# One decoder step on one core: the prompt's block-sparse attention moved between the column chunks of the input projections, value pages in four slots, state copies issued per column tile

## The chip, the core and the metric

The kernel runs on one core of a Trainium2 chip. The core has a matrix engine (TensorE, PE in the rows; PEld is its weight load), a vector engine (VectorE, DVE), a scalar engine (ScalarE, ACT), GpSimd (POOL) and a sync engine (SyncE, SP) that here only issues transfers. Each runs its own list of instructions in order and waits for the others by semaphores. Transfers are issued from SP, ACT and POOL and are carried by 16 DMA engines. The metric is the time of one launch in microseconds of device time; three runs of the kernel before gave 1238.43, 1243.85 and 1244.03 us, median 1243.85.

## The reference

One layer of a decoder for 256 prompt tokens and 8 sample tokens with 2048 past tokens each, model width 1024, all in float32:

```python
h = normalize(x) * (1 + scale1) + shift1            # shift, scale from silu(c) @ w_ada + b_ada
qa, ka, va, qb, kb, vb, ga, gb = split(h @ w_in)     # 3 x 512, 3 x 768, 2 x 1024 columns
# branch A, block-sparse (8 heads): blocks of 256 keys, the 3 best fully past blocks and the own block
oa = softmax(qa @ ka.T / 8 + bias) @ va              # prompt: one block; samples: pages of a K/V cache
# branch B, dilated windows (3 dilations 1, 4, 16 x 4 heads, 128 steps), merged by softmax denominators
ob = merge_dilations(qb, kb, vb, window_states)
mix = (sigmoid(ga) * (oa @ w_proj_a) + sigmoid(gb) * (ob @ w_proj_b)) @ w_out
x = LN1(ALPHA * x + gate1 * mix)
x = LN2(ALPHA * x + gate2 * top2_of_8_in_top1_of_4_experts(normalize(x) * (1 + scale2) + shift2))
# also returned: the new K/V rows, and the window states of 128, 512 and 2048 rows per sample, moved on by one row
```

For the prompt, 256 tokens are one block of branch A, so its attention is plain causal attention over 256 keys. For a sample, 16 pages of 128 keys (and then 16 of values) are read through a page table: 8 samples x 16 pages x 256 KB = 33.6 MB of keys and as much of values. A window state of dilation 16 is 4 MB per sample, so moving the states on is a copy of memory to memory of about 33 MB for dilation 16, 8 MB for dilation 4 and 2 MB for dilation 1.

## The kernel before, in words

The kernel is written engine by engine: each engine's block is a list in the order of the code, loops unrolled but for a few, and nothing reorders it. PSUM has 8 banks; `take` makes PE wait until a bank is free, `done` tells that it is full, `filled` and `freed` are the other engine's side.

Weights come through a ring of six slots of 2 MB in SBUF. Slots 0 to 3 carry, in turn, four tiles of `w_ada`, the twelve tiles of `w_in`, eight more of `w_ada`, and the weights of the projections behind the attention; POOL issues each load when the tile that stood in the slot was used. Slots 4 and 5 carry the key pages (two halves of 8 pages per sample, issued by SP), three key windows of the states, the value pages (half 0 issued by SP, half 1 by POOL, L287), two value windows, and then expert weights. In what follows a page half is 8 pages, 2 MB.

The stages, in order of time:

1. Conditioning and normalization (to 67 us).
2. The twelve column tiles of `h @ w_in`, t = 0 to 11. A column chunk is 128 columns of the result, turned (`win_T`, L378, 8 matmuls of 264 columns). Values (tiles 2, 6 and half of 7) are computed unturned (`win_v`, L388, three chunks of 128, 128 and 8 rows). ACT brings each chunk from PSUM to SBUF, and from tile 7 on through a sigmoid into `gates`. Beside it DVE works on the key pages: it multiplies a page half by the sample's query (L1038) and sums over the head (L1041), 32 instructions on the 16 halves; the next half is loaded into a slot when the sum on it is done. After tile 5 the keys are turned back (L420) and stored; ACT waits there for the first stores before it reuses their buffer.
3. Selection: the scores of the three windows, the ranks of the blocks, the remaining tiles of `w_ada`, the softmax of the samples (272 to 354 us).
4. Attention (354 to 559 us): 24 units in a pipeline over the engines, 16 of branch A (head, query half) and 8 of branch B (each with three dilations): PE multiplies the scores (L500), DVE scales, adds the bias and takes the maximum (L1175, L1180), ACT takes the exponential (L896), DVE normalizes (L1187, L1188), PE turns the weights (L511), ACT copies them, PE multiplies by the values (L522), DVE copies the result. Between units, two of every three steps hold one page half of a sample's values (`sample_values`, L480, 8 matmuls of 512 columns), with the own token's row (L484) and the four columns of the result (L491) behind it. A half's slot is loaded again when PE has read it.
5. The sample's windows, the output projections, LN1, router (559 to 716 us).
6. The experts, 16 pairs, two in the ring at a time (716 to 1184 us), and the end (to 1237 us).

The state copies (L788) are issued by ACT: one of dilation 16 at the end of the selection, three within the attention, the other four and those of dilations 4 and 1 in stage 5.

The lines that set the order around the change, on PE and on DVE:

```python
for n in range(len(units) + 2):                  # PE, stage 4
    if n < len(units):
        scores(n)
    if 1 <= n <= len(units):
        turn_weights(n - 1)
    if n >= 2:
        values(n - 2)
    if n % 3 and n < len(units):
        sample_values(n // 3, n % 3 - 1)
    if n % 3 == 1 and n >= 4:
        sample_columns(n // 3 - 1)
```

Of the kernel before, what the change touches and what calls it, by code (L numbers as in the profile page):

```python
# [22 lines left out]
NB = 8  # L23
# [40 lines left out]
O_TOE, O_SMP, O_ZERO = 0, 4 * VLEN, 4 * VLEN + (NPG + NG) * P  # L64
O_END = O_ZERO + 8


def trunk(nc, x_prompt, x_sample, k_pages, v_pages, page_table, st1, st4, st16, c_prompt, c_sample,
# [5 lines left out]
    with ctx:  # L74
# [55 lines left out]
        kst = [work[:, i * 1280:(i + 1) * 1280] for i in range(2)]  # L130
        hT3 = hT[:, :].rearrange("p (k n) -> p k n", k=KC)
        zT3 = zT[:, :].rearrange("p (c n) -> p c n", n=NT)
        oT3 = qbc[:, 0:6 * NT].rearrange("p (c n) -> p c n", n=NT)
        gates3 = gates[:, :].rearrange("p (c n) -> p c n", n=NT)
        toe_a = hT[:, 0:HA * SEQ].rearrange("p (h k) -> p h k", k=SEQ)
# [10 lines left out]
        pk = [work[:, i * 768:(i + 1) * 768] for i in range(2)]  # L146
        pT = [work[:, 1536 + i * 768:1536 + (i + 1) * 768] for i in range(2)]
# [37 lines left out]
        s_pst, s_vm, s_oa, s_odt, s_vhi, = (sem(n) for n in "s_pst s_vm s_oa s_odt s_vhi".split())  # L185

        s_lg, s_pexp, s_pn, s_pT, s_po, = (sem(n) for n in "s_lg s_pexp s_pn s_pT s_po".split())
# [12 lines left out]
        s_y, s_out, s_st, s_vout, = (sem(n) for n in "s_y s_out s_st s_vout".split())  # L200

        s_dve, s_pool, = (sem(n) for n in "s_dve s_pool".split())
        s_vread = [sem("s_vread0"), sem("s_vread1")]
        s_gat = [sem(f"s_gat{t}") for t in range(3)]
# [28 lines left out]
        for n, name in enumerate(weights):  # L233
            ring_take(name, n % 4)
        for b in range(NB):
# [4 lines left out]
        v_val0 = slot_v[4]  # L240
        for b in range(NB):
            ring_take(("v", b, 0), 4, HPG)
# [15 lines left out]
        def filled(eng, key):  # L258
# [9 lines left out]
        Q_AFTER = {0: (0, 1, 2, 3), 3: (4,), 5: (5,), 6: (6,), 7: (7,)}  # L268
# [3 lines left out]
                [("b", h, qt) for h in range(HB) for qt in range(2)]  # L272

# [8 lines left out]
        def load_pages(eng, cache, b, hh, landed_):  # L282

            for k in range(HPG):
                page = eng.value_load(pt[0:1, bass.ds(b * NPG + (hh * HPG + k), 1)], min_val=0, max_val=cache.shape[1] - 1)
                src = cache[0, bass.ds(page, 1)].rearrange("o t h d -> (o t) (h d)")
                eng.dma_start(ring[:, 4 + hh, k * AW:(k + 1) * AW], src).then_inc(landed_, 16)  # L287
# [5 lines left out]
        def _(pe):  # L293
# [88 lines left out]
            def win_v(w, c0, n):  # L382

                for t, (t0, tn) in enumerate(TT):
                    bk = take(("v", c0, t), acc[0] % 2)
                    acc[0] += 1
                    for k in range(KC):
                        i = mm(bk[0:tn, 0:n], hT3[:, k, t0:t0 + tn], w[:, k, 0:n], start=(k == 0), stop=(k == KC - 1))  # L388
                    done(("v", c0, t), i)
                return i  # L390
# [1312 lines left out]
```

## Time and profile before

| | us |
|---|---|
| median of three runs | 1243.85 |
| lowest and highest of them | 1238.43 and 1244.03 |
| the profiled execution | 1238.67 |
| its span, first to last instruction | 1237.0 |

Of the span PE is busy 910.7 us (74%), its weight load 496.4 (40%), DVE 355.7 (29%), ACT 182.8 (15%) and POOL 118.1 (10%); the transfers are 396.28 MB. These shares are means over stages with different limits: in the experts' stage the DMA engines are busy throughout, in the column tiles PE is, in the attention neither is. So the stages are read one by one, each by what ends the waits in it. The mean granted clock of TensorE is 0.846 of full speed (2.4 GHz; the other level is 1.2 GHz, 0.5 in the rows).

### The profile page before, as it was taken

Reading aid. Unit: us, or ns where it says so; the run is one execution under the profiler, and the core shown is the slowest. Engines: PE = TensorE matmul, PEld = TensorE weight load, DVE = VectorE, ACT = ScalarE, POOL = GpSimd, SP = SyncE. Lnnn points to the kernel's source line nnn. Section 1 sums busy time; section 2 is a strip of 40 time slices with the busy share of each in tenths; the row PEclk is TensorE's granted clock in tenths of the full one; section 3 lists DMA queues with packets and bytes.
Section 4 is the critical chain, followed back from the end, with each engine's and each line's share of the span. In section 5 each row is a group of like instructions: output and inputs, shape, how many; then the busy total and the mean of one; then the engine's idle time right before and its main releaser. Section 6 shows DMA issues by size and latency. Waiting matters only on the chain.

```text
span 1237.0 us, 13516 instructions
## 1 busy us (share of the span) xinstructions
PE 910.7 (74%) x4562; PEld 496.4 (40%) x4562; DVE 355.7 (29%) x539; ACT 182.8 (15%) x431; POOL 118.1 (10%) x169
## 2 busy tenths in 40 slices
PE   2799979987536774779993378887777878787850
PEld 2575855876422332444872343322232323322310
DVE  2027757774421221231336411000000000000008
ACT  1310121112120111120002221111011111111110
POOL 2010000010111211112000100000000000000020
PEclk9589989997765565689995579999999999999995
DMA  9946897794995776667999739999999999999931
GB/s 325 387 160 217 309 339 265 268 321 163 380 382 190 222 243 227 231 210 245 364 367 360 312 149 425 426 422 425 425 426 427 426 424 427 425 425 426 425 153 71
DMA packets 81882, 396.28 MB, mean 320 GB/s; under 512 B 9763, under 2 KB 17336, under 8 KB 64633
## 3 DMA queue, kind: packets, MB, share of 16 engines
q1 hardware_dynamic: 53330, 263.40, 54.0%
q0 software_dynamic: 25168, 85.91, 19.7%
q10 hardware_dynamic: 3344, 46.44, 10.2%
q8 instruction: 25, 0.41, 0.1%
q14 instruction: 15, 0.12, 0.0%
HBM read 387.82 MB, written 58.10 MB: 360 GB/s over the span
## 4 chain that ended last, share of the span: by engine, by line
PE 48%; DMA 34%; DVE 8%; issue 4%; ACT 3%; SPq 1%; POOL 1%; ACTq 1%; POOLq 0%; DVEq 0%
DMA ring<-in_w_exp_up_dram 24%; PE bank L673 11%; PE bank L378 11%; PE bank L388 4%; DMA ring<-in_cache_v_pages_dram 4%; DMA ring<-in_w_ada_dram 4%; PE bank L480 3%; PE bank L588 2%; PE bank L522 2%; PE bank L500 2%; PE bank L575 1%; PE bank L433 1%; PE bank L511 1%; PE bank L550 1%; PE bank L553 1%
## 5 line engine op out<-in xcount | busy, mean ns | idle before, releaser
L673 PE MATMUL bank<-ring,hT 128*64 128x512 f32 x1024 | 248.2, 640 | 41.7 <-DMA ring<-in_w_exp_up_dram 39.2
L673 PEld LDWEIGHTS bank<-ring,hT 128*64 128x64 f32 x1024 | 94.5, 146 | 194.0 <-issue 193.5
L1402 DVE TENSOR_TENSOR hT<-hT,bank 128x256 f32<-128x256 f32 x32 | 19.3, 602 | 414.6 <-ACT hT L973 414.6
L691 PE MATMUL bank<-ring,hT 128*64 128x512 f32 x512 | 116.9, 597 | 19.4 <-DVE hT L1405 19.4
L378 PE MATMUL bank<-hT,ring 128*128 128x264 f32 x576 | 131.1, 390 | 0.0
L378 PEld LDWEIGHTS bank<-hT,ring 128*128 128x128 f32 x576 | 110.1, 192 | 21.4 <-issue 2.6
L1038 DVE TENSOR_TENSOR ring<-ring,qbc 128x4096 f32<-128x4096 f32 x16 | 70.8, 4423 | 110.9 <-ACTq L718 64.0
L710 ACT ACTIVATE work<-bank 128x512 f32<-128x512 f32 (+6 forms) x97 | 41.5, 436 | 227.4 <-PE bank L691 142.5
L1530 POOL DMA_INDIRECT expert_rows<-work,ridx x32 | 31.1, 971 | 460.5 <-ACT work L710 352.4
L1041 DVE TENSOR_REDUCE S<-ring 128x4096 f32 x16 | 70.7, 4420 | 2.3 <-DVE ring L1038 0.2
L691 PEld LDWEIGHTS bank<-ring,hT 128*64 128x64 f32 x512 | 40.4, 136 | 75.4 <-issue 75.4
L480 PE MATMUL bank<-ring 128*32 128x512 f32 x256 | 48.6, 900 | 29.0 <-DMA ring<-in_cache_v_pages_dram 29.0
L388 PE MATMUL bank<-ring,hT 128*128 128x512 f32 (+3 forms) x144 | 53.8, 533 | 0.0
L327 PE MATMUL bank<-ring,cT 128*32 128x128 f32 x768 | 33.9, 350 | 26.2 <-DMA ring<-in_w_ada_dram 25.8
L973 ACT ACTIVATE hT<-bank 128x256 f32<-128x256 f32 x32 | 12.3, 384 | 256.8 <-PE bank L673 256.8
L287 POOL DMA_DIRECT2D ring<-in_cache_v_pages_dram x64 | 34.5, 539 | 158.0 <-issue 158.0
L511 PE MATMUL bank<-cst,work 128*128 128x128 f32 x60 | 18.7, 400 | 37.2 <-DVE work L1188 35.1
L327 PEld LDWEIGHTS bank<-ring,cT 128*32 128x32 f32 x768 | 29.2, 143 | 31.3 <-DMA ring<-in_w_ada_dram 16.1
L680 PE MATMUL bank<-cst,hT 128*128 128x128 f32 x64 | 14.0, 300 | 35.6 <-DVE hT L1402 35.6
L896 ACT ACTIVATE work<-work,stat 128x128 f32<-128x128 f32 (+3 forms) x24 | 13.5, 561 | 150.9 <-DVE stat L1180 150.9
L388 PEld LDWEIGHTS bank<-ring,hT 128*128 128x128 f32 (+1 forms) x144 | 22.7, 161 | 29.2 <-issue 26.5
L710 ACT ACTIVATE zT<-bank 128x264 f32<-128x264 f32 (+1 forms) x22 | 9.0, 410 | 156.1 <-DVEq L996 90.8
(296 smaller groups left out, 827.5 us busy)
## 6 DMA issues: line engine op xcount, KB each, us to landing
ring<-in_w_exp_up_dram SPq DMA_DIRECT2D x32, 2048.0 KB, 21.8
ring<-in_w_exp_down_dram SPq DMA_DIRECT2D x32, 2048.0 KB, 21.6
ring<-in_w_exp_gate_dram SPq DMA_DIRECT2D x32, 2048.0 KB, 17.4
ring<-in_cache_k_pages_dram SPq DMA_DIRECT2D x128, 256.0 KB, 4.2
out_dram<-in_state_dil_kv_dram ACTq DMA_DIRECT2D x8, 4064.0 KB
ring<-in_w_ada_dram POOLq DMA_DIRECT2D x12, 2048.0 KB, 13.2
ring<-in_w_in_dram POOLq DMA_DIRECT2D x11, 2048.0 KB, 12.2
ring<-in_cache_v_pages_dram SPq DMA_DIRECT2D x64, 256.0 KB, 3.0
```

The source lines that it names most:

```text
L287: eng.dma_start(ring[:, 4 + hh, k * AW:(k + 1) * AW], src).then_inc(landed_, 16)
L327: i = mm(bk[32 * j:32 * j + 32, 0:P], cT[:, k * 9:k * 9 + 32], w[:, k, j * P:(j + 1) * P], start=(k == 0), stop=(k == KC - 1))
L378: i = mm(bk[:, 0:NT], w[:, k, j * P:(j + 1) * P], hT3[:, k, :], start=(k == 0), stop=(k == KC - 1))
L388: i = mm(bk[0:tn, 0:n], hT3[:, k, t0:t0 + tn], w[:, k, 0:n], start=(k == 0), stop=(k == KC - 1))
L480: i = mm(bk[32 * j:32 * j + 32, :], pst[b % 2][:, 32 * q:32 * q + 32], vt[:, k, :], start=(q == 0), stop=(q == 3 and j > 0))
L511: i = tr(bk[:, kt * P:(kt + 1) * P], pk[n % 2][:, c:c + P], ident)
L673: i = mm(side(2, half).rearrange("p (m n) -> p m n", m=2), xT[s][:, k, :], w[:, :, k, half * 256:(half + 1) * 256], start=(k == 0), stop=( ...
L691: i = mm(side(4, half), aT[:, a:a + SLOT], w[:, f, half * 512:(half + 1) * 512], start=(f == 0), stop=(f == FC - 1))
L710: return A(out, in_, ACT.Copy)
L1038: V.tensor_tensor(k3, k3, qbc[:, bb * AW:(bb + 1) * AW].unsqueeze(1).to_broadcast([P, HPG, AW]), ALU.mult).then_inc(s_kmul, 1)
L1041: V.tensor_reduce(S[:, bass.ds(n * (HPG * HA), HPG * HA)], kt.rearrange("p (m d) -> p m d", d=HD), AX.X, ALU.add).then_inc(s_kred, 1)
L1530: pool.indirect_dma_start(out=ys_d[:, :], out_offset=bass.IndirectOffsetOnAxis(ap=ridx[:, u:u + 1], axis=0), in_=yrow[u], in_offset=None, ...
```

## The change

The 16 units of branch A leave stage 4 and are done in stage 2, in 20 steps between the column chunks of the tiles 2 to 7 (the table `STEPS`). A step n on PE is the scores of unit n, the turned weights of unit n - 3 and the values of unit n - 4; ACT takes the exponential of unit n - 1 there, copies the turned weights of n - 3 and, in DVE's place, the result of n - 4. On DVE a unit's two parts stand between the single instructions of the key pages. The units of A have four buffers for the weights, and banks 4 to 7; their results go to the rows of `zT` where the queries were. The bias table of A is loaded before the tiles instead of behind them, into `gates`, and the turned keys of the prompt's two tiles are stored after tile 5, those of the samples after tile 6; before the first gate is written (column `GA`, in tile 7) ACT waits for the stores that use that buffer.

In stage 4 the 8 units of B are left, each with both page halves of one sample. The value pages have four slots (`VSLOT`): samples 0, 2, 4, 6 in slots 4 and 5, samples 1, 3, 5, 7 in slots 2 and 3. The two tiles of `w_out`, which had slots 2 and 3 at that time, are loaded behind the last value pages.

The eight copies of dilation 16 are issued by ACT after each of the tiles 4 to 11; those of dilations 4 and 1 by SP behind the first six loads of expert weights, in runs of at most 16384 bytes.

```diff
+        NUA, NUB = 2 * HA, 2 * HB
+        STEPS = {2: (0, 1, 2), 3: (3, 4, 5, 6), 4: (7, 8, 9, 10), 5: (11, 12, 13, 14), 6: (15, 16, 17), 7: (18, 19)}
...
+            def prompt_a(n):
+
+                if n == 0:
+                    pe.wait_ge(s_z, 8)
+                if n < NUA:
+                    scores(n)
+                if 3 <= n < NUA + 3:
+                    turn_weights(n - 3)
+                if n == 4:
+                    pe.wait_ge(s_vrow, 3)
+                if 4 <= n < NUA + 4:
+                    values(n - 4)
...
                 if t in V_TILES:
-                    i = win_v(w, *V_TILES[t])
+                    for tt in range(3):
+                        i = win_v(w, *V_TILES[t], tt)
+                        if steps:
+                            prompt_a(steps.pop(0))
                 for j in range(V_TILES[t][1] // P if t in V_TILES else 0, width // P):
                     i = win_T(w, 4 * t + j, j)
+                    if steps:
+                        prompt_a(steps.pop(0))
...
-            for n in range(len(units) + 2):
...
+            for m in range(NUB + 2):
+                if m < NUB:
+                    scores(NUA + m)
+                if 1 <= m <= NUB:
+                    turn_weights(NUA + m - 1)
+                if m < NB:
+                    sample_values(m, 0)
+                if m >= 2:
+                    values(NUA + m - 2)
+                if m < NB:
+                    sample_values(m, 1)
+                if 1 <= m <= NB:
+                    sample_columns(m - 1)
...
+                        if c == GA:
+                            act.wait_ge(s_kout[0], 8 * 16)
                         freed(("z", c), A(gates3[:, c - GA, :], bk[:, 0:NT], ACT.Sigmoid))
...
+                if t >= 4:
+                    n = (P * DIL[2] - 1) // 16 * 16 * 512
+                    src = st16[0, t - 4].rearrange("w a h d -> (w a h d)")[512:512 + n]
+                    dst = d16s[0, t - 4].rearrange("w a h d -> (w a h d)")[0:n]
+                    act.dma_start(dst.rearrange("(a m) -> a m", a=16), src.rearrange("(a m) -> a m", a=16)).then_inc(s_stb, 16)
...
+            for n in range(4):
+                page_scores(n)
+            for n in range(NUA + 2):
+                if 2 <= n:
+                    norm(n - 2)
+                if n < NUA:
+                    logits(n)
+                page_scores(4 + n)
+            for n in range(NUA + 6, 4 * NB):
+                page_scores(n)
...
-            load_pages(pool, v_pages, 0, 1, s_vhi)
-            with pool.Fori(1, NB) as b:
-                pool.wait_ge(s_vread[1], b)
-                pool.sem_inc(s_pool, 1)
-                load_pages(pool, v_pages, b, 1, s_vhi)
-
-            pool.wait_ge(s_po, len(units))
+            load_pages(pool, v_pages, 0, 1, VSLOT[1], v_full[1])
+            filled(pool, last_use[("ada", 11)])
+            load_pages(pool, v_pages, 1, 1, VSLOT[3], v_full[3])
+            with pool.Fori(1, NB // 2) as i:
+                for odd in range(2):
+                    pool.wait_ge(s_vread[1], 2 * i + (odd - 1))
+                    pool.sem_inc(s_pool, 1)
+                    load_pages(pool, v_pages, 2 * i + odd, 1, VSLOT[2 * odd + 1], v_full[2 * odd + 1])
+
+            pool.wait_ge(s_vread[0], NB)
+            load_w(("wo", 0))
+            pool.wait_ge(s_vread[1], NB)
+            load_w(("wo", 1))
```

Here `page_scores(n)` is one of the 32 instructions on the key pages, the multiplication of a half for even n and its sum for odd n.

Three places where the order of instructions differs follow. The first is PE at tiles 2 and 3; `ring` is the weight tile, `hT` the normalized tokens, `zT` the turned result of the columns, `cst` an identity matrix. Before:

```order
L388 MATMUL bank<-ring,hT 128x512 x16
L388 MATMUL bank<-ring,hT 8x512 x8
L378 MATMUL bank<-hT,ring 128x264 x32
L411 MATMUL bank<-cst,zT 128x128 x4
L378 MATMUL bank<-hT,ring 128x264 x64
```

And PE at the same place now, from the first chunk of tile 2 to the third of tile 3:

```order
L401 MATMUL bank<-ring,hT 128x512 x8
L414 MATMUL bank<-zT 128x128
L401 MATMUL bank<-ring,hT 128x512 x8
L414 MATMUL bank<-zT 128x256
L401 MATMUL bank<-ring,hT 8x512 x8
L414 MATMUL bank<-zT 128x128
L391 MATMUL bank<-hT,ring 128x264 x8
L414 MATMUL bank<-zT 128x256
L425 MATMUL bank<-cst,work 128x128
L391 MATMUL bank<-hT,ring 128x264 x8
L414 MATMUL bank<-zT 128x128
L425 MATMUL bank<-cst,work 128x128 x2
```

Behind every chunk of 8 matmuls there is now the score of one unit (L414) and, from the fourth step on, the turning of the weights of another (L425), which waits for DVE. The second place is DVE on the key pages of the second sample; `S` are the page scores, `qbc` the query, spread over the partitions. Before, where the two instructions on a half follow each other:

```order
L1038 TENSOR_TENSOR ring<-ring,qbc 128x4096
L1040 REGISTER_ALU
L1041 ISA
L1041 TENSOR_REDUCE S<-ring 128x64
L1032 REGISTER_ALU
L1036 REGISTER_ALU
```

And DVE there now; `stat` are a unit's maximum and sum:

```order
L1086 TENSOR_TENSOR ring<-ring,qbc 128x4096
L1110 SCALAR_TENSOR_TENSOR work<-bank,gates 128x256
L1115 TENSOR_REDUCE stat<-work 128x1
L1090 TENSOR_REDUCE S<-ring 128x64
L1123 RECIPROCAL stat<-stat 128x1
L1124 TENSOR_SCALAR work<-work,stat 128x128
L1110 SCALAR_TENSOR_TENSOR work<-bank,gates 128x128
L1115 TENSOR_REDUCE stat<-work 128x1
```

Between the multiplication and the sum of a page half now stand the normalization of one unit and the scores of the next but one. The third place is PE in the attention, at two units of branch B (`work` their weights, `v` the prompt's values). Before:

```order
L500 MATMUL bank<-zT 128x128 x3
L511 MATMUL bank<-cst,work 128x128 x6
L522 MATMUL bank<-work,v 64x128 x3
L480 MATMUL bank<-ring 32x512 x8
L491 MATMUL bank<-rinv,ring 128x1 x4
L500 MATMUL bank<-zT 128x256 x3
```

And PE now, one unit with all that stands between its scores and the next unit's:

```order
L414 MATMUL bank<-zT 128x128 x3
L425 MATMUL bank<-cst,work 128x128 x6
L551 MATMUL bank<-ring 32x512 x8
L436 MATMUL bank<-work,v 64x128 x3
L551 MATMUL bank<-ring 32x512 x8
L555 MATMUL bank<-v,ring 8x512
L562 MATMUL bank<-rinv,ring 128x1 x4
L414 MATMUL bank<-zT 128x256 x3
```

A step now holds two page halves (L551) in place of one or none, the first of them between the turned weights and the values.

## Rows read from the trace of the kernel before

**Rows 1.** The page's head.

```profile
span 1237.0 us, 13516 instructions
```

**Rows 2.** Busy time by stage: stretch, length, busy us (count) per engine, PEclk, DMA share, GB/s.

```profile
122.00:167.00 45.00, 45.00 (x210) 38.45 (x210) 28.28 (x7) 5.88 (x14) 3.16 (x4) 1.00 0.91 324
180.00:272.00 92.00, 92.00 (x371) 66.01 (x372) 67.55 (x17) 11.54 (x26) 4.46 (x5) 0.98 0.81 276
122.00:354.00 232.00, 189.96 (x1268) 146.65 (x1268) 146.72 (x74) 43.50 (x121) 21.40 (x29) 0.89 0.84 301
354.00:559.00 205.00, 137.40 (x596) 62.78 (x595) 49.30 (x152) 30.77 (x102) 30.37 (x57) 0.65 0.71 235
772.00:1184.00 412.00, 325.69 (x1374) 121.93 (x1376) 30.55 (x84) 53.62 (x90) 26.15 (x28) 0.95 1.01 424
```

**Rows 3.** The chain of waits, column tiles and projections: start, us, what.

```profile
171.22 6.57 DMA out_dram<-v
...
222.04 49.86 PE bank L378 x224
...
611.82 28.76 PE bank L588 x128
```

**Rows 4.** DVE's timeline on the key pages: start, us, instruction [idle before <-releaser].

```profile
110.66 4.42 DVE L1038 TENSOR_TENSOR ring<-ring,qbc 128x4096 f32<-128x4096 f32 x1 [7.31 <-DMA ring<-in_cache_k_pages_dram]
115.22 4.42 DVE L1041 TENSOR_REDUCE S<-ring 128x4096 f32 x1
...
255.21 4.42 DVE L1038 TENSOR_TENSOR ring<-ring,qbc 128x4096 f32<-128x4096 f32 x1 [1.01 <-DMA ring<-in_cache_k_pages_dram]
...
271.38 4.42 DVE L1041 TENSOR_REDUCE S<-ring 128x4096 f32 x1
```

**Rows 5.** DVE's timeline on units of branch A.

```profile
354.83 0.29 DVE L1180 TENSOR_REDUCE stat<-work 128x1 f32<-128x128 f32 x1
355.28 0.42 DVE L1175 SCALAR_TENSOR_TENSOR work<-bank,hT 128x256 f32<-128x256 f32 x1 [0.17 <-PE bank L500]
355.74 0.42 DVE L1180 TENSOR_REDUCE stat<-work 128x1 f32<-128x256 f32 x1
...
361.57 0.15 DVE L1187 RECIPROCAL stat<-stat 128x1 f32<-128x1 f32 x1
361.76 0.35 DVE L1188 TENSOR_SCALAR work<-work,stat 128x256 f32<-128x256 f32 x1
```

**Rows 6.** PE's timeline in the attention.

```profile
410.14 3.64 PE L480 MATMUL bank<-ring 128*32 128x512 f32 x16
...
526.17 1.13 PE L500 MATMUL bank<-zT 64*128 64x256 f32 x4
...
534.10 0.81 PE L500 MATMUL bank<-zT 64*128 64x128 f32 x4
...
540.39 2.28 PE L480 MATMUL bank<-ring 128*32 128x512 f32 x16
542.60 1.05 PE L491 MATMUL bank<-rinv,ring 128*128 128x1 f32 x8
543.59 1.13 PE L500 MATMUL bank<-zT 64*128 64x256 f32 x4
...
553.35 1.02 PE L484 MATMUL bank<-v,ring 8*8 8x512 f32 x2
...
555.65 2.18 PE L522 MATMUL bank<-work,v 128*64 128x128 f32 x18
```

**Rows 7.** A state copy in the attention: its issue on ACT.

```profile
457.37 0.54 ACTq L788 DMA_DIRECT2D out_dram<-in_state_dil_kv_dram  x1
```

**Rows 8.** Busy time in the stretch behind that issue.

```profile
457.00:482.00 25.00, 9.52 (x37) 3.88 (x35) 4.12 (x13) 2.63 (x9) 4.30 (x8) 0.57 0.92 323
```

**Rows 9.** POOL's timeline, its last page issue of the half that lands there.

```profile
470.20 0.54 POOL L287 DMA_DIRECT2D ring<-in_cache_v_pages_dram  x1 [0.69 <-issue]
```

**Rows 10.** PE's timeline, its wait for that half.

```profile
482.57 3.64 PE L480 MATMUL bank<-ring 128*32 128x512 f32 x16 [13.13 <-DMA ring<-in_cache_v_pages_dram]
```

More of the change, by code:

```diff
@@ L380, in win_T, with win_v @@
                 return i
[L382 to L389, printed above, removed]
+            def win_v(w, c0, n, t):
+                t0, tn = TT[t]
+                bk = take(("v", c0, t), acc[0] % 2)
+                acc[0] += 1
+                for k in range(KC):
+                    i = mm(bk[0:tn, 0:n], hT3[:, k, t0:t0 + tn], w[:, k, 0:n], start=(k == 0), stop=(k == KC - 1))
+                done(("v", c0, t), i)
                 return i
@@ L394, in spread, with scores @@
                 return zT3[:, row, SEQ + b:SEQ + b + 1].to_broadcast([P, P])
+            def scores(n):
+                u = units[n]
+                nk = P * (u[2] + 1)
+                for gi, (qr, kr, par, _) in enumerate(heads(u)):
+                    bk = take(("sc", n, gi), 4 + (n + gi) % 2)
+                    done(("sc", n, gi), mm(bk[:, 0:nk], zT3[par * HD:(par + 1) * HD, qr, u[2] * P:(u[2] + 1) * P],
+                                           zT3[par * HD:(par + 1) * HD, kr, 0:nk], start=True, stop=True))
@@ new lines, in turn_weights @@
+            def turn_weights(n):
+                u = units[n]
+                nk = P * (u[2] + 1)
+                pe.wait_ge(s_pn, n + 1)
+                for gi in range(len(heads(u))):
+                    bk = take(("pt", n, gi), 6 if n < NUA else 2 + (n + gi) % 2)
+                    for kt in range(u[2] + 1):
+                        c = gi * nk + kt * P
+                        i = tr(bk[:, kt * P:(kt + 1) * P], weights_of(n)[:, c:c + P], ident)
+                    done(("pt", n, gi), i)
@@ new lines, in values @@
+            def values(n):
+                u = units[n]
+                hh = heads(u)
+                pe.wait_ge(s_pT, n + 1)
+                bk = take(("po", n), 7 if n < NUA else n % 2)
+                par = u[1] % 2
+                for gi, (_, _, _, vc) in enumerate(hh):
+                    for kt in range(u[2] + 1):
+                        i = mm(bk[par * HD:(par + 1) * HD, 0:P], v[:, kt, vc:vc + HD],
+                               turned_of(n)[:, gi * SEQ + kt * P:gi * SEQ + (kt + 1) * P],
+                               start=(gi == 0 and kt == 0), stop=(gi == len(hh) - 1 and kt == u[2]))
+                done(("po", n), i)
@@ new lines, in prompt_a, with turn_keys @@
+            def prompt_a(n):
[9 more added lines that the diff above has]
+                    values(n - 4)
+            def turn_keys(tt):
+                t0, tn = TT[tt]
+                for n, (r0, rn, _) in enumerate(KT):
+                    bk = take(("kt", tt, n), 2 + (tt * 3 + n) % 2)
+                    for j in range(rn):
+                        i = tr(bk[0:tn, j * P:(j + 1) * P], zT3[:, r0 + j, t0:t0 + tn], ident)
+                    done(("kt", tt, n), i)
```

407 lines of the change are left out of this document (199 added, 208 removed).

## The prediction, made before the changed kernel ran

> **What bounds the kernel now.** I read the page's head for the span, then busy time by stage, then the chain of waits, and last the timelines of DVE and PE in the two stages that the change touches. The span is 1237.0 us [rows 1]; the profiled execution took 1238.67 us, 1.67 more, and my sum is made against it. It lies at the low end of the three runs (1238.43 to 1244.03), whose median is 0.4% above it; half a per cent, 6 us, is about what a measurement of this kernel can tell from no change.
>
> The reader is to see five stretches in [rows 2]. In the tiles 3 to 5 PE is busy 45 of 45 us at granted clock 1.00, in the tiles 6 to 11 92 of 92: PE is the bound there, while the DMA engines move 324 and 276 GB/s. In the attention PE is busy 137 of 205 us at a granted clock of 0.65, DVE 49, ACT 31, and the DMA engines move 235 GB/s: nothing is full, the stage is a chain of short waits. The experts run at 424 GB/s with a DMA share of 1.01; what comes before can't shorten them, it can only let them start earlier. So the change is worth what it takes from the 205 us, less what it adds to the 232 us ahead of them.
>
> **The change, part by part.**
>
> *Attention, what leaves.* 24 units become 8. I take the length of a step from two adjacent ones of branch B [rows 6]: from 526.17 to 534.10 a wide unit without a page half takes 7.93 us; from 534.10 to 543.59 a narrow one takes 9.49, of which the half is 2.28 and the columns 1.05, so 6.16 without. Mean 7.05. Now each step holds two halves, one own row (1.02) and one set of columns: 2 x 2.28 + 1.02 + 1.05 = 6.63. A step is 13.7 us, eight are 109; the first has no weights to turn and the last two steps only finish units, and the first half now stands where PE used to wait for weights' copies. I take 104, so 205 - 104 = 101 us less. Bounds: if every matmul ran as slowly as the half at 410.14 (3.64 for 2.28, a factor of 1.6), a step would be about 21 us, the stage 167. From below POOL sets the limit: it issues a page in 0.54 + 0.69 = 1.23 us [rows 9], 64 pages take 79 us.
>
> *Attention, the pages.* Four slots let both halves of sample 1 load before the stage, and the half for sample b+2 has the whole step b+1 to land. Before, PE waited 13.13 us [rows 10] for a half behind a state copy issued at 457.37 [rows 7]; the copy and two halves, 8.4 MB, shared the next 25 us at 323 GB/s [rows 8]. No copy is left in the stage, so I count no wait for pages. At 13 us a step the pages need 4.2 MB / 13 = 323 GB/s, below the 424 of the experts [rows 2]. The tiles of w_out come behind the last halves: 4.2 MB, 10 us at 424 GB/s, and their first use is 611.82 - 559 = 53 us after the stage [rows 3]: nothing. Stage 5, with fewer copies in it, I also leave as it is.
>
> *Column tiles, what is added.* For PE little: a pair of units (narrow and wide) has 9 matmuls of 128 columns, and 9 such (18 records) took 2.18 us [rows 6]; 8 pairs are 17.4 us, 1.1 a unit. A chunk is 49.86 / 14 = 3.56 us [rows 3]. A step of PE could thus be 4.65 us. But the step turns weights that DVE has normalized one iteration earlier, and each DVE iteration holds one instruction on the key pages. That alone is 115.22 - 110.66 = 4.56 us [rows 4]; a unit's vector work is 0.42 + 0.42 + 0.15 + 0.35 = 1.34 for a wide one and about 1.0 for a narrow one [rows 5], 1.2 in the mean, so 5.8 with gaps. And DVE waits for pages, too: the next sample's half is loaded only after the sum on this one. A sample took (255.21 - 110.66) / 6 = 24.1 us [rows 4]; now one unit's work stands between multiplication and sum, inside that loop, so 25.4 a sample, 6.35 an iteration. The 12 steps in the tiles 3 to 5 take 76 us instead of 45: 31 more, of which PE's own matmuls are a part.
>
> The rest of this stage: three scores in tile 2, 1.5; the units that are finished in the tiles 6 and 7, 6; the wait of 6.57 for the first key stores [rows 3] goes, since the buffer is asked for one tile later, -6.6. In its place ACT waits in tile 7, before the first gate, for the samples' key stores, which stand on its queue behind three state copies; behind ACT's wait stand the gates' chunks, and PE has two banks before it stops. A copy of 4.16 MB is 13 us at 323 GB/s, and two of the three were issued a tile or more before: I take 3, bounds 0 and 20. For steps at a lower clock, since PE now idles 1.7 us in each, 4. Together 31 + 1.5 + 6 - 6.6 + 3 + 4 = 39. DVE's keys end later, too, but before the last chunk, which moves by the 39 as well: before they ended at 275.8 [rows 4], 4 us behind it, and what was then their last wait runs beside chunks now. Bounds: from below the 17 us of matmuls; from above the transfers.
>
> *State copies.* Seven copies, 29 MB, come into the stretch from 122 to 354 us (the eighth was there). It moves 301 x 232 = 70 MB [rows 2], so 99 now; sample 1's value pages and the w_out tiles cancel. At 424 GB/s 99 MB are 233 us: just the length it had. At the 323 GB/s seen with a copy in flight [rows 8] they are 306, 74 more. With 39 us more of time the stretch needs 365 GB/s, so some of the copies' tail reaches the selection, beside the windows and the last tiles of w_ada. I take 8 us, bounds 0 and 35.
>
> The Trainium skill's page "DMA: Bandwidth & Descriptors" (Specifications) gives about 358 GB/s as what one core gets from memory; by it 99 MB would be 277 us, 45 more, and the sum 1183. The experts' 424 GB/s do not agree with that limit, so I keep my own.
>
> *The sum.* 1238.67 - 101 + 39 + 8 = 1185 us.
>
> **The rivals.**
>
> *A: the key pages hide the units.* DVE waits up to 7.31 us per sample for pages [rows 4]; if the units' vector work falls into these waits and PE runs at its own pace, the tiles lose only the 17 us of matmuls and the copies find room: 1238.67 - 101 + 17 = 1155. For it: DVE's own work is 5.8, not 6.35, and loads may land sooner. Against: 5.8 is already above PE's 4.65.
>
> *B: the attention runs at the half level of the clock.* The stage had 0.65, with steps that waited; if it gets no better, half of the way from 104 to 167 us is lost: 135, and the time 1185 + 31 = 1216. For it: DVE still has to see the new scores before it normalizes the unit that PE turns next, so each step keeps a wait. Against: the added halves are 33% more matmuls per step in the place of waiting.
>
> The Trainium skill's page "TensorE: Matmul & The Clock Gate" (HAM oscillation) says that idle gaps between bursts of matmuls bring the clock back to half, so that each burst starts slow. The attention's 0.65 beside the tiles' 1.00 [rows 2] agrees; by that rule alone case B would be the likelier one.
>
> *C: slower.* The copies make the stage ahead of the attention a transfer stage. They share the 16 engines with the key pages that DVE waits for and with the weight tiles. The mechanism decides below 290 GB/s: 99 MB then take 342 us, 110 more than before, and nothing is left of the 101. At the 276 GB/s of the tiles 6 to 11 [rows 2] they take 359 us, and the time is 1238.67 + 127 - 101 = 1265. For it: page halves and a copy together moved only 323. Against: at 276 the DMA share was 0.81, at 323 it was 0.92 with POOL's issue of pages in the way, and not all copies must land before the attention.
>
> **How the numbers follow.** The forecast has 0.54, A 0.20, B 0.15, C 0.09; 0.02 is for the rest. Faster by over 0.5% hold the forecast, A and B, 0.88 with a little for what else may fail; C gives 0.08 to slower and the remainder, with losses that just cancel the gain, 0.04 to the same. The range goes from A with an attention of 92 us, 1143, to B with 10 us more, 1226. The forecast's own range is 1165 to 1205.
>
> **What would show it.** Right: in tiles 3 to 5 PE waits at the turned weights for DVE's normalization, with steps of 6 to 7 us; the last gate's chunk ends near 311 us instead of 272; the attention starts near 400 and takes about 104 us, without a wait for value pages; the experts' stage keeps its length. Wrong: waits of weight tiles or of key pages far over 8 us in the column tiles (C), a granted clock near 0.6 and halves of 3.6 us in the attention (B), or steps near 4.7 us in the tiles (A).

## The result: slower by 0.9%, where 4.3% faster was forecast

The changed kernel takes 1251.76 us (median of 8 runs, 1249.39 to 1258.57), the kernel before 1242.11 beside it; the ratio is 1.0089, with a 95% interval of 1.0067 to 1.0111. The forecast was 1185, the range 1143 to 1226. The page's head of the changed kernel answers to [rows 1], and its busy time by stage to [rows 2] (stretch, length, busy us with counts of PE, PEld, DVE, ACT, POOL, granted clock, DMA share, GB/s):

```profile
span 1247.7 us, 13415 instructions
```

```profile
122.00:168.00 46.00, 43.32 (x197) 31.56 (x196) 39.38 (x38) 12.69 (x42) 2.65 (x3) 1.00 0.77 254
168.00:217.00 49.00, 26.65 (x121) 19.48 (x120) 25.63 (x25) 9.96 (x29) 1.39 (x3) 0.82 0.82 296
217.00:318.00 101.00, 98.27 (x422) 68.83 (x421) 37.07 (x16) 16.66 (x42) 4.57 (x6) 0.99 0.95 346
318.00:387.00 69.00, 0.48 (x5) 0.29 (x3) 26.11 (x6) 0.01 (x1) 0.77 (x1) 0.53 0.84 302
462.50:574.00 111.50, 92.98 (x493) 40.41 (x494) 27.30 (x72) 17.28 (x56) 27.59 (x50) 0.74 0.93 325
785.00:1195.00 410.00, 325.16 (x1376) 118.86 (x1377) 30.51 (x83) 53.32 (x90) 26.74 (x28) 0.95 1.01 424
122.00:387.00 265.00, 168.72 (x739) 120.16 (x737) 128.19 (x84) 39.33 (x112) 9.37 (x12) 0.84 0.86 309
```

The row to look at first is 318 to 387: 69 us in which PE is busy 0.48 us. Nothing like it was there before, when the last key page was done 4 us behind the last chunk [rows 4]. The attention, from its first scores at 462.5 us, takes 111 us for the 205 of [rows 2], 7 over the forecast's 104; the experts have the same 424 GB/s. So 93 us were gained, and something ahead of the attention took more than that: its first scores stand 109 us later than before. The chain of waits says what (start, us, what):

```profile
170.14 20.46 DMA ring<-in_cache_k_pages_dram
...
209.81 20.43 DMA ring<-in_cache_k_pages_dram
...
265.73 33.96 DMA ring<-in_cache_k_pages_dram
...
312.48 17.82 SPq L300
...
346.74 22.84 DMA ring<-in_cache_k_pages_dram
...
382.91 4.43 DVE S L1090
```

From 124 us on the chain is that of the key pages, and from 170 on most of it is their landing and (SPq L300) SyncE held up while it issues them. Before, this chain ran through chunks [rows 3]. DVE's group of the multiplication on key pages has the sum (count | busy, mean ns | idle before it, and what ended it):

```profile
L1086 DVE TENSOR_TENSOR ring<-ring,qbc 128x4096 f32<-128x4096 f32 x16 | 70.7, 4422 | 199.8 <-DMA ring<-in_cache_k_pages_dram 136.4 <-ACTq L760 63.4
```

136.4 us of waits for pages. In the kernel before, of whose waits [rows 4] show two, they add up to 46.9 us on 11 halves (releaser: us, times):

```profile
  DMA ring<-in_cache_k_pages_dram: 46.9, 11
```

DVE's timeline dates the change of manner (a wait stands in brackets ahead of its releaser):

```profile
150.28 4.42 DVE L1086 TENSOR_TENSOR ring<-ring,qbc 128x4096 f32<-128x4096 f32 x1 [2.14 <-DMA ring<-in_cache_k_pages_dram]
...
190.63 4.43 DVE L1086 TENSOR_TENSOR ring<-ring,qbc 128x4096 f32<-128x4096 f32 x1 [18.38 <-DMA ring<-in_cache_k_pages_dram]
...
353.51 4.42 DVE L1086 TENSOR_TENSOR ring<-ring,qbc 128x4096 f32<-128x4096 f32 x1 [44.85 <-DMA ring<-in_cache_k_pages_dram]
```

The wait is 2.14 us at 150 us, with the units of branch A already in the loop, and 18.38 at 190.63. Between the two stands the first large copy on ScalarE's queue, the counterpart of [rows 7]:

```profile
169.19 0.66 ACTq L908 DMA_DIRECT2D out_dram<-in_state_dil_kv_dram  x1
```

### The profile page after: what moved, and what is told of

Its sections match the earlier page's. It is cut to its first block, busy times and chain, and to the rows that moved or that the text cites. A ratio compares the mean times of both kernels' runs of the same rounds, so it can differ in the third digit from the quotient of the medians.

```text
span 1247.7 us, 13415 instructions
## 1 busy us (share of the span) xinstructions
PE 885.0 (71%) x4562; PEld 480.0 (38%) x4562; DVE 349.3 (28%) x523; ACT 186.8 (15%) x448; POOL 118.4 (9%) x169
## 4 chain that ended last, share of the span: by engine, by line
DMA 36%; PE 35%; DVE 13%; SPq 7%; issue 5%; ACT 3%; POOL 1%; POOLq 0%; ACTq 0%; DVEq 0%
DMA ring<-in_w_exp_up_dram 22%; PE bank L715 11%; DMA ring<-in_cache_k_pages_dram 8%; SPq L300 4%; PE bank L551 3%; DMA ring<-in_w_ada_dram 3%; DVE ring L1086 2%; DVE S L1090 2%; PE bank L391 2%; PE bank L630 2%; SPq L298 2%; PE bank L733 2%; PE bank L401 2%; DMA ring<-in_cache_v_pages_dram 1%; PE bank L617 1%
## 5 line engine op out<-in xcount | busy, mean ns | idle before, releaser
L715 PEld LDWEIGHTS bank<-ring,hT 128*64 128x64 f32 x1024 | 90.1, 144 | 191.5 <-issue 191.5
L391 PE MATMUL bank<-hT,ring 128*128 128x264 f32 x576 | 134.4, 393 | 0.0
L1086 DVE TENSOR_TENSOR ring<-ring,qbc 128x4096 f32<-128x4096 f32 x16 | 70.7, 4422 | 199.8 <-DMA ring<-in_cache_k_pages_dram 136.4
L503 PE MATMUL bank<-cst,zT 128*128 128x128 f32 x96 | 19.1, 384 | 78.4 <-ACT qbc L934 78.4
L733 PEld LDWEIGHTS bank<-ring,hT 128*64 128x64 f32 x512 | 42.0, 141 | 79.0 <-issue 79.0
L752 ACT ACTIVATE work<-bank 128x512 f32<-128x512 f32 (+5 forms) x91 | 38.1, 427 | 223.8 <-PE bank L733 147.7
L1090 DVE TENSOR_REDUCE S<-ring 128x64 f32<-128x4096 f32 x16 | 70.6, 4414 | 0.2
L503 PEld LDWEIGHTS bank<-cst,zT 128*128 128x128 f32 x96 | 18.3, 286 | 79.3 <-ACT qbc L934 79.0
L425 PE MATMUL bank<-cst,work 128*128 128x128 f32 x60 | 17.4, 379 | 39.1 <-DVE work L1124 35.7
L551 PE MATMUL bank<-ring 128*32 128x512 f32 x256 | 42.7, 804 | 0.5 <-DMA ring<-in_cache_v_pages_dram 0.5
L300 POOL DMA_DIRECT2D ring<-in_cache_v_pages_dram x64 | 34.5, 538 | 70.9 <-issue 70.9
L752 ACT ACTIVATE zT<-bank 128x264 f32<-128x264 f32 (+2 forms) x38 | 13.3, 351 | 160.4 <-DVEq L1044 92.4
```

Source lines behind the costliest of these rows:

```text
L300: eng.dma_start(ring[:, slot, k * AW:(k + 1) * AW], src).then_inc(landed_, 16)
L391: i = mm(bk[:, 0:NT], w[:, k, j * P:(j + 1) * P], hT3[:, k, :], start=(k == 0), stop=(k == KC - 1))
L503: i = mm(bk[:, j * P:(j + 1) * P], spread(ZROW[QB] + 2 * g + j, b), ident, start=True, stop=True)
L551: i = mm(bk[32 * j:32 * j + 32, :], pst[b % 2][:, 32 * q:32 * q + 32], vt[:, k, :], start=(q == 0), stop=(q == 3 and j > 0))
L715: i = mm(side(2, half).rearrange("p (m n) -> p m n", m=2), xT[s][:, k, :], w[:, :, k, half * 256:(half + 1) * 256], start=(k == 0), stop=( ...
L733: i = mm(side(4, half), aT[:, a:a + SLOT], w[:, f, half * 512:(half + 1) * 512], start=(f == 0), stop=(f == FC - 1))
```

## Experiments

The theories: "copies" says that the large state copies make the key pages late (by their long runs, by their bytes, or by holding up SyncE's issues), "units" that the units of branch A slow the key loop by themselves. Each time is a median; a ratio is to the kernel before on the same chip, with its 95% interval. "Large copies" are the eight of 4064 KB.

**Copies back.** The `if t >= 4` block in the tile loop goes; the copies are issued behind the tiles of w_ada, in the attention, and behind the waits of the projections.

```diff
+            big_copy(0)
...
+                if m in (2, 4, 6):
+                    big_copy({2: 1, 4: 2, 6: 3}[m])
...
+            for b, s_, at in ((4, s_u, 2), (5, s_u, 6), (6, s_mix, 1), (7, s_mix, 3),):
+                act.wait_ge(s_, at)
+                big_copy(b)
```

> The changed kernel, but the eight large state copies stand on ScalarE's queue where they stood before: one behind the tiles of w_ada, three in the attention, four in the projections. Theory 'copies': the +111 us ahead of the attention come from key pages (2 KB rows) that land late beside copies; without copies there the last chunk ends near 290 (317.6 in the changed kernel), the key pages near 300 (387), DVE's waits for key pages fall from 136 us to under 50, and the time is 1250 - 90 + 10 for three copies in the attention, 1160 to 1185 us. Theory 'units': the units of branch A between the two passes over a key page slow the key loop by themselves, the copies are innocent; then the key pages still end beyond 370 and the time stays within 10 us of 1250, or above it by the copies in the attention.

Measured: 1229.04 us, ratio 0.990 (0.987 to 0.993). The last chunk ends at 306 us (290 expected), the last reduction on a key page at 292 (300), and the waits are 35.5 us:

```profile
L1095 DVE TENSOR_TENSOR ring<-ring,qbc 128x4096 f32<-128x4096 f32 x16 | 70.8, 4422 | 98.2 <-ACTq L760 62.7 <-DMA ring<-in_cache_k_pages_dram 35.5
```

The units alone make the keys end 16 us later than before (276), of the 111. The time missed by 44 us, since I had counted 10 us for the copies in the attention. From the first value half to the projections it took 189 us (390 to 579), the changed kernel 137 (464 to 601): 52 us, 13 for each of the four copies beside it, the first of which was issued at 379. The chain shows where:

```profile
375.57 29.50 DMA ring<-in_cache_v_pages_dram
...
429.33 13.29 DMA ring<-in_cache_v_pages_dram
...
457.10 30.39 DMA ring<-in_cache_v_pages_dram
...
506.09 30.01 DMA ring<-in_state_dil_kv_dram
```

The last of these is the windows' load. A copy delayed each of the loads that stood beside it on this chain.

**Copies alone.** The kernel before with `if t >= 4: state_copies(t - 4)` in the tile loop, and without the eight large copies' old places; the units stay in the attention.

> The kernel before with one edit: the large state copies are issued one per column tile from tile 4, all units of the attention stay where they were. Theory 'copies': the key pages end 60 to 110 us later than 276, as in the changed kernel; the attention, with no copy in it, gives back the 13 us wait for value pages and at most 25 in all; the time is 1242 + 60 - 25 to 1242 + 110 - 13, 1277 to 1339 us. Theory 'units': without the units in the column tiles nothing is late, the key pages end before 290 and the time is 1215 to 1240 us.

Measured: 1317.85 us, ratio 1.0624 (1.0601 to 1.0646). The key pages end at 387 us in place of 276, as late as in the changed kernel, with 157.7 us of waits and no unit in the tiles. In the kernel before, that part of the change alone costs 76 us.

**Runs of 2 KB.** One argument more on the changed kernel's copies, at their own points:

```diff
-                    act.dma_start(dst.rearrange("(a m) -> a m", a=16), src.rearrange("(a m) -> a m", a=16)).then_inc(s_stb, 16)
...
+                act.dma_start(dst.rearrange("(a m) -> a m", a=16), src.rearrange("(a m) -> a m", a=16),
+                      max_dma_last_dim=2048).then_inc(s_stb, 16)
```

> The changed kernel, but each large state copy is cut into runs of 2048 bytes, the length of a key page's rows, in place of 65 KB; same queue, same points. Three versions of the theory 'copies'. Runs: a long run holds a DMA engine while page rows stand behind it; with equal lengths the key pages get their share, DVE's waits for pages fall from 136 us to 50 to 80 and the time is 1170 to 1210 us. Bytes: 33 MB more in the stretch cost the same whatever their cut; the time stays within 1% of 1250. Issue path: SyncE's DMA issues (17.8 us at worst for 0.33) are held up by ScalarE's, and 2032 descriptors a copy in place of 64 make that longer; the time is over 1260 us.

Measured: 1239.55 us, ratio 0.9979 (0.9962 to 0.9997). The waits fell to 49.2 us, and the last reduction on a page ends at 319. Over the same stretch the engines moved the same: 330 GB/s with 65 KB runs, 333 with 2 KB. The pages didn't lack rate, they lacked their part of it. First the changed kernel's row, then this one's:

```profile
168.00:318.00 150.00, 124.92 (x542) 88.31 (x541) 62.69 (x41) 26.62 (x70) 5.96 (x9) 0.93 0.90 330
```

```profile
168.00:318.00 150.00, 120.75 (x505) 82.83 (x504) 89.37 (x48) 26.54 (x71) 5.84 (x8) 0.90 0.90 333
```

The time missed (1170 to 1210) for another reason. ScalarE, which has the evictions of the tiles and the selection to do, stands at its own DMA issues (a copy is now 2032 descriptors, not 64). The chain has it at these four places; the last copy's own issue (at 333 us) took another 18.00 us:

```profile
203.96 13.24 ACTq L864
...
251.54 9.69 ACTq L871
...
321.10 11.85 ACTq L879
...
351.08 13.75 ACTq L938
```

From the last key page to the first value half it now takes 131 us (319 to 450), 77 in the changed kernel.

**Copies from GpSimd.** `big_copy(n - 12)` behind `load_w(weights[n])` for n from 12 to 19, 65 KB runs; none on ScalarE.

> The changed kernel, but the large state copies are issued by GpSimd, each behind the load of the weight tile that stands at that point in its queue, in place of ScalarE; same 65 KB runs, about the same times. Issue path (SyncE's issues are held up by ScalarE's): SyncE's issues take 0.33 us again, the waits for key pages fall to under 60 us and the time is 1170 to 1200 us. Runs or bytes: nothing changes for the pages, waits of 110 to 150 us, the time within 1.5% of 1250; if GpSimd's queue is held by a copy, weight tiles land later and it is up to 20 us more.

Measured: 1245.57 us, ratio 1.0032 (1.0014 to 1.0050); waits for key pages 118.6 us, and SyncE is still held up at its own issues though ScalarE issues no copy:

```profile
310.38 5.49 SPq L300
...
316.72 7.16 SPq L300
...
324.72 44.26 DMA ring<-in_cache_k_pages_dram
```

So it isn't ScalarE's issue that holds SyncE up, and the issuing queue of the copies matters little.

**Runs of 16 KB.** The same edit with 16384.

> The changed kernel with the copies at its own points but in runs of 16 KB (256 descriptors a copy, between 64 of 65 KB and 2032 of 2 KB). Theory 'runs, taken in turn': with one run of 16 KB per row of 2 KB a copy still takes 8 of 9 parts of what they share, so the waits for key pages are 100 to 130 us (136 at 65 KB, 49 at 2 KB) and the time within 1% of 1250. If instead a queue is served for a fixed time or the wait goes with the run's length alone, a quarter of the run gives a quarter of the extra waits: 65 to 80 us of waits, time 1190 to 1220, as long as ScalarE's queue does not fill as it did at 2 KB.

Measured: 1247.24 us, ratio 1.0047 (1.0019 to 1.0076); waits 128.3 us. Taking a quarter of the run takes next to nothing off the waits, as turns by runs would have it, and unlike turns by time.

**All copies late.** `for b, s_, at in ((0, s_u, 1), (1, s_u, 2), (2, s_u, 4), (3, s_u, 6), (4, s_u, 8), (5, s_mix, 1), (6, s_mix, 3), (7, s_mix, 5),):` in the output projections, none before.

> The changed kernel, but all eight large state copies (65 KB runs) are issued from the output projections on, at eight points of ScalarE's queue there. Theory 'runs' (a copy in 65 KB runs is served ahead of everything in short rows, so it costs its own length wherever something waits for rows, and little where nothing does): tiles as in the run with the copies back (chunks end near 306), attention and selection as in the changed kernel (84 and 137 us), so the projections start near 527 in place of 601 and the time is 1250 - 74 to 1250 - 55 if the copies' tail delays the first experts by up to 20: 1176 to 1195 us. Theory 'bytes' (33 MB cost their time anywhere): 33 MB at 424 GB/s are 78 us, so the time stays near 1229 to 1250.

Measured: 1217.22 us, ratio 0.9807 (0.9774 to 0.9840). The projections start at 526, as expected (527), but the time is 22 us above the expected range: the scatter of the token rows, 3.5 us from issue to landing before, takes 36.7 in the median here, and stands on the chain:

```profile
643.77 40.17 DMA listed_tokens<-v,didx
```

**The kernel before with late copies.** Its four copies ahead of the projections are moved into them.

> The kernel before with the four large state copies that stood ahead of the output projections (one behind the tiles of w_ada, three in the attention) moved into them; all units of the attention stay where they were. It gives the worth of that half of the change alone. Theory 'runs': a copy in the attention costs 10 to 17 us, as in the run with the copies back (three cost 52), so the time falls by 30 to 50: 1192 to 1212 us. My prediction put only the 13 us of one wait on the copies there: 1225 to 1230 us.

Measured: 1257.42 us, ratio 1.0126 (1.0101 to 1.0151): both figures missed, and for one cause. From the first value half to the projections it is 202 us (357 to 559) in place of 229, so the copies had cost 27 there; but the scatter lands after 48.16 us now, for 2.52 on the chain before:

```profile
679.05 48.16 DMA listed_tokens<-v,didx
```

What one place gives, the other takes back.

**Three early, five late.** The first three large copies in 2 KB runs, ahead of tile 0 and behind the tiles 1 and 3; five in 65 KB runs in the projections.

> The changed kernel with three copies early, in runs of 2 KB (ahead of the first column tile, behind tile 1, behind tile 3), and five late in 65 KB runs in the output projections, as the kernel before had them there. If 2 KB runs let the key pages pass (49 us of waits with all eight in the tiles) and the stretch of 67 to 122 us with 190 GB/s has room, the time is that of the run with all copies late, or up to 15 us less if their tail delays the first experts there: 1165 to 1190 us. If ScalarE's queue fills (14 us at worst with 2 KB runs) or the first weight tiles land late, 5 to 30 us more than with all late.

Measured: 1186.68 us, ratio 0.9555 (0.9533 to 0.9577), 5.2% under the changed kernel. Waits for key pages are 36.0 us, ScalarE isn't held up by a copy in the tiles, and what is left of the loss is the scatter:

```profile
642.11 15.26 DMA listed_tokens<-v,didx
```

**Three early in 65 KB runs.** One edit to that: `big_copy(b, 2048)` becomes `big_copy(b)` for the three.

> The run with three early copies (1187 us) with one edit: the three early copies are in 65 KB runs again, not 2 KB. Theory 'runs': each costs the loads beside it about its own length, 12 us; the weight tiles of the first column tiles and the key pages of samples 2 and 3 land late, PE stalls in the tiles 0 to 5, and the time is 10 to 35 us longer, 1197 to 1222. If what counted was only that these copies came early, where there is room, the run's length changes nothing: 1187 within 6 us.

Measured: 1205.46 us, ratio 0.9696 (0.9664 to 0.9728): 18.8 us longer by the runs' length alone, as expected. The pages' waits rise by 25 us, and the last chunk ends at 329 in place of 305:

```profile
L1099 DVE TENSOR_TENSOR ring<-ring,qbc 128x4096 f32<-128x4096 f32 x16 | 70.7, 4422 | 124.3 <-ACTq L760 63.6 <-DMA ring<-in_cache_k_pages_dram 60.7
```

```profile
L1099 DVE TENSOR_TENSOR ring<-ring,qbc 128x4096 f32<-128x4096 f32 x16 | 70.8, 4423 | 100.2 <-ACTq L760 64.2 <-DMA ring<-in_cache_k_pages_dram 36.0
```

The upper row has 65 KB runs, the lower 2 KB.

**Five early, three late.** Two more copies in 2 KB runs, behind the tiles 6 and 9.

> The changed kernel with five copies early in runs of 2 KB (ahead of the first column tile, behind the tiles 1, 3, 6 and 9) and three late in 65 KB runs in the output projections. In the run with three early ones the token scatter still waited 15 us behind the five late ones, and the tiles 6 to 11 moved 250 GB/s. If a late copy costs the scatter its length and a 2 KB copy in the tiles next to nothing, the time falls by 8 to 15: 1172 to 1179 us. If the key pages of the samples 5 to 7 or ScalarE's full queue (a wait of 14 us with all eight in the tiles) take it back, 1183 to 1205.

Measured: 1182.59 us, ratio 0.9526 (0.9493 to 0.9558); the interval overlaps that with three early. The scatter lands in 3.5 us again, but the last chunk ends 7 us later (312), where ScalarE stood at its queue for 9.56:

```profile
235.73 9.56 ACTq L871
```

**The kernel before with three early, five late.** The units stay in the attention.

> The kernel before, all units in the attention, with the copies as in the run with three early ones: three early in 2 KB runs, five late in 65 KB runs. The difference to that run (1187) is the worth of the units' move and the four slots with copies out of the way. From the stages seen: attention 202 us without copies in place of 229 from the first value page to the projections, scatter about 12 later: 1242 - 27 + 12, 1215 to 1232 us; the units' half is then worth 30 to 45 us. My prediction's own terms (101 less, 13 of them the copies', 39 more) make it 49: 1236.

Measured: 1236.15 us, ratio 0.9951 (0.9922 to 0.9979), 4 us above the range from the stages and at the figure from my prediction's terms. With the large copies in the same places in both, the rest of the change (the units, the four slots, the small copies' new place, which no run takes apart) is worth 1236.15 - 1186.68 = 49.5 us. But the early copies do not cost both the same. In this kernel the waits for key pages are 67.1 us, 20 more than the 46.9 before, and the keys end at 297, 20 behind the last chunk:

```profile
L1038 DVE TENSOR_TENSOR ring<-ring,qbc 128x4096 f32<-128x4096 f32 x16 | 70.8, 4423 | 130.9 <-DMA ring<-in_cache_k_pages_dram 67.1
```

The profiled execution is the slowest of the six (1244.92), so this row may overstate it. The same difference with all copies late is 1257.42 - 1217.22 = 40.2, and with the copies in their old places 13 (1242.06 before, 1229.04 in the run with the copies back).

**No large copies.** The changed kernel without them (that output is left out).

> The changed kernel without the eight large state copies: that part of the output (33 MB) is left out, so the time is only a bound for where they could be hidden. Tiles end near 304, projections begin near 524 as in the runs with late copies, and the scatter waits for nothing: 1165 to 1175 us. If the time is near 1187, three early and five late copies are hidden already; my forecast of 1185 counted 8 us for them, so 1177 without.

Measured: 1173.0 us, ratio 0.9447 (0.9419 to 0.9476). In the places and runs that the change gave them the copies cost 1251.8 - 1173.0 = 79 us; with five early and three late 10 (1182.59).

## Why the prediction was wrong

*The attention: right in its sum, by luck in its parts.* 101 less was forecast, 93 came, and PE's waits for value pages add up to 0.5 us, its weight load's to 2.3. The 101 held 13 for the copies and so 88 for the units and slots. From the first value half to the projections it was 229 us before, 202 with the copies moved away, 137 without large copies and with the units moved: 27 were the copies' and 65 the rest's. A step is about 14 us (13.7 forecast). Two errors partly cancelled in it: the first half of each pair still ran slowly, the second faster than I took:

```profile
500.73 0.69 PE L425 MATMUL bank<-cst,work 128*128 128x128 f32 x2 [2.04 <-DVE work L1124]
502.12 0.48 PE L425 MATMUL bank<-cst,work 128*128 128x128 f32 x1 [0.70 <-ACT work L752]
502.53 3.64 PE L551 MATMUL bank<-ring 128*32 128x512 f32 x16
...
507.60 1.92 PE L551 MATMUL bank<-ring 128*32 128x512 f32 x16
```

3.64 us for a half, and 1.92 for the next with the same 8 matmuls (16 records), 5.56 together, where I took 2.28 for each [rows 6]. Busy time in the two stretches shows why (columns as in the stages above; the granted clock is third from the end):

```profile
502.50:506.10 3.60, 3.60 (x18) 0.60 (x17) 0.00 (x0) 0.68 (x3) 1.55 (x3) 0.50 1.05 384
507.60:509.50 1.90, 1.90 (x18) 0.46 (x18) 0.00 (x0) 0.00 (x0) 0.00 (x0) 1.00 0.58 159
```

0.50 is the level of 1.2 GHz, 1.00 that of 2.4. The first half follows two short waits, the second follows work. So rival B came true for one half of each pair; with 0.74 over the stage for 0.65 before, and 111 us for its 135, its 31 us did not.

*The units in the tiles: near in the number, wrong in the mechanism.* The forecast had each step wait for DVE. The steps in the tiles 3 and 4, ahead of the first copy, are 4.9 to 5.8 us, not 6.35:

```profile
131.70 0.49 PE L414 MATMUL bank<-zT 64*128 64x128 f32 x2
...
136.60 0.70 PE L414 MATMUL bank<-zT 64*128 64x256 f32 x2
...
141.83 0.49 PE L414 MATMUL bank<-zT 64*128 64x128 f32 x2
...
147.62 0.70 PE L414 MATMUL bank<-zT 64*128 64x256 f32 x2
```

That is rival A's manner. With no large copies the last chunk ends at 303 us, 31 later than before, where 39 was forecast and A had 17. From 122 us to the last chunk PE was busy 25.7 us more than before and idle only 5.3 more (the upper row is the kernel before, the lower the one without large copies):

```profile
122.00:272.00 150.00, 143.64 (x632) 108.20 (x632) 108.55 (x26) 22.73 (x50) 8.49 (x11) 0.97 0.85 296
122.00:303.00 181.00, 169.33 (x735) 120.84 (x734) 129.33 (x87) 38.95 (x111) 8.50 (x11) 0.97 0.76 256
```

So most of the 31 is work of PE, not waits for DVE, and why it is more than A's 17 is open. DVE's waits for pages shrink from 46.9 to 33.1 us, so part of the units' work falls into them; before, they were also longer than the 7.31 that I called the most (8.53 for one half). In the prediction's own terms the units' half was worth 101 - 13 (the wait put on the copies) - 39 = 49. That one pair of runs gave 49.5 is luck: without large copies I estimate 39, from the two kernels with late copies (1257.42, less the 45.6 that its scatter lands later than before, less 1173.0), because the attention gave 65 where 88 was forecast, and the first value half came 27 later where 39 was.

*The copies: wrong, and this is the step that failed.* I wrote 8 us, with bounds of 0 and 35, and "DVE's keys end later, too, but before the last chunk". They ended 111 us later (387.3 for 275.8), 70 behind the last chunk. The forecast without its copies' term is 1177; without the copies the kernel takes 1173.0. With them the term is 79 in place of 8: 71 us, of an error of 67, since the rest came out 4 lower.

The fault was to size the term by bytes and rate. I divided 99 MB by a mean rate, found that 365 GB/s would do, and let the copies share what is left over. Rival C stood in the right place and at about the right price (127 us more there; 111 came), but its condition, a rate below 290 GB/s, was not met: the stretch of 122 to 387 moved 309. What counted was who is served while a copy is in flight. The trace counts the transfers of each queue. Where the queues of ScalarE (q10, the copies), GpSimd (q0) and SyncE (q1, the key pages) had work together, they got the same number of transfers, whatever the length of one. From 320 to 340 us of the changed kernel (queue: transfers, MB, share of the 16 engines):

```profile
q10 hardware_dynamic: 111, 6.18, 89.0%
q0 software_dynamic: 112, 0.45, 7.2%
q1 hardware_dynamic: 112, 0.20, 5.0%
```

And from 290 to 310 us with the copies in runs of 2 KB:

```profile
q10 hardware_dynamic: 1630, 3.31, 42.4%
q1 hardware_dynamic: 1629, 2.81, 36.7%
```

With 16 KB runs the three had 333, 336 and 333 transfers from 320 to 340 us, and the key pages 0.61 of 7.14 MB. So the pages' part of the bytes went by the copies' run length: 0.20 of 6.83 MB, 0.61 of 7.14, 2.81 of 8.21. Key pages come in rows of 2 KB and are loaded one half at a time into each of two slots, the next only after the sum on the one that stood there, so DVE waits out most of such a delay. The waits beyond the 33.1 us of the kernel without large copies, per copy: 65 KB runs 103 / 8 = 12.9 us from ScalarE and 85.5 / 8 = 10.7 from GpSimd, 16 KB runs 95 / 8 = 11.9, 2 KB runs 16 / 6 = 2.7 (the last two of the eight came after the pages were done); of three early ones 27.6 / 3 = 9.2 at 65 KB and 2.9 / 3 = 1.0 at 2 KB. A copy of 4.16 MB at the 330 GB/s of that stretch is 12.6 us (an estimate): here a copy in long runs delayed the short rows beside it by about its own length. The price of 2 KB runs is less certain: 1.0 and 2.7 us here, but 6.7 (20 / 3) in the kernel before with three early copies.

The Trainium skill's page "DMA: Bandwidth & Descriptors" (Queues, rings and completion order) says that each engine goes round its queues packet by packet, and that a packet is a number of descriptors. The equal counts above agree. By that a queue with runs eight times as long gets about eight times the bytes (5.15 MB for 0.61 with 16 KB runs), and with 65 KB or 16 KB runs the pages' part is small either way, while 2 KB makes the parts about equal; 12.9, 11.9 and 2.7 us a copy agree. It is the rule that spoke against this change, and I hadn't weighed it. How many descriptors make a packet, no run here shows.

Nor did I see how much the copies had cost in their old places: 27 us in the attention, where I counted one wait of 13.13 [rows 10]. So the change moved a cost that I had not sized to a stage that had no slack for it, and moving it on to the projections did the same to the scatter. The four kernels with the units moved order by what stands beside the copies: 1251.8 (key pages), 1229.0 (value pages, windows), 1217.2 (scatter), 1186.7 (2 KB runs beside the pages, fewer beside the scatter).

Left open: how many descriptors a queue takes before its engine stands still, and whether SyncE's 17.82 us are its own full queue (no row shows its fill; the run with GpSimd's copies only rules out ScalarE's issue); and why three early copies in 2 KB runs cost the kernel before more than the changed one.

## What to carry to other kernels

That the DMA engines have a share to spare doesn't make a large transfer off the path free: look at what lands beside it, at its rows' length and at whether the waiter asks for the next load only after this one. Cut such a copy into runs as short as its neighbours' rows where they are waited for, and issue it where nothing is waited for; but not so many at once that the issuing engine, with work of its own, stands at its queue. Moving a cost is no gain until the stage it moves to has been read the same way. The best version here kept the change, moved the copies and cut five of them into 2 KB runs, and takes 1182.59 us, 4.7% less than before; the one with three early copies (1186.68) can't be told from it.

## What the runs showed of the hardware

- Three queues with work at the same time got 111, 112 and 112 transfers in 20 us, of 6.18, 0.45 and 0.20 MB: equal numbers, not equal bytes.
- Two kernels moved 330 and 333 GB/s over the same 150 us; the waits for key pages (2 KB rows) were 136 and 49 us in all, by the run length of another transfer alone.
- An issue of 0.3 to 0.7 us can hold its engine for long: 17.82 us on SyncE, 13.24 on ScalarE with two copies in 2 KB runs before it, 18.00 for the eighth of them.
- A scatter of token rows that lands in 3.5 us (median) took 36.7 behind eight large copies.
